# Last FFN down projection with tokens on TensorE's stationary side, and its norm along the free axis

## The diff under test

The last FFN's down projection is turned round. The hidden activations become the stationary operand and the weights move, 512 features at a time, so that the output has tokens on the partitions. Its norm is a sum along the free axis, and the output leaves as rows of tokens.

- The two prompt tiles (128 tokens each) take, for each of the 22 hidden blocks, three float32r products in two halves of 512 features.
- The 64 sample tokens (`C_TILE`) take two plain float32 products per hidden block, one for each half of the features; the two halves write PSUM partitions 0 to 63 and 64 to 127. Their activations are copied to `HC` by GpSimd.
- The residual `X` is turned into token rows by 24 transposes during the up projection (`turn_x`), and kept by ScalarE (`keep_x`).
- Weights come as 22 DMAs of 512 KB into six buffers, each split into high and low parts.
- For the last four hidden blocks the order is by token tile: each tile is finished and normed (`last_norm`) while the next is multiplied; the sample tile is the last. Its two halves' sums of squares are added by one small matmul.

The core of the diff:

```diff
+LAST_AT = AT_DOWN[1]
+LATE, LATE_KEPT = 6, 4
+TURNED_BY = [8, 11, 14]
...
+        XT = place("XT", [P, C_TILE, D_MODEL], F32, states_home)
+        XC = place("XC", [P, D_MODEL // 2], F32, states_home + size([P, 2 * D_MODEL]))
+        GAIN_ROW = place("GAIN_ROW", [P, D_MODEL], F32, states_home + size([P, 5 * D_MODEL // 2]))
+        GAIN_C = place("GAIN_C", [P, D_MODEL // 2], F32, states_home + size([P, 7 * D_MODEL // 2]))
+        HC = place("HC", [P, FT, N_SAMPLE], F32, y_at)
+        YT = place("YT", [P, C_TILE, D_MODEL], F32, xh_at)
+        YC = place("YC", [P, D_MODEL // 2], F32, xh_at + size([P, 2 * D_MODEL]))
...
+        LATE_RAW = [RAW[slot][:, 0:D_MODEL] for slot in kept] + [RAW_TAIL[:, :], RAW_XL[:, :], RAW_G[:, :]]
+        LATE_LO = [WL[slot][:, D_MODEL:] for slot in kept] + [WH[1][:, D_MODEL:], LO_XL[:, :], LO_G[:, :]]
+        LATE_HI = [WH[slot][:, 0:D_MODEL] for slot in kept] + [WH[2][:, D_MODEL:], HI_XL[:, :], HI_Y[:, :]]
...
+        def last_bank(t):
+
+            return PS[:, 4, :] if t == C_TILE else PS[:, 6 - 4 * t:8 - 4 * t, :].rearrange("p b n -> p (b n)")
+
+        BOTH_SUM = PS[:, 0, 0:1]
...
-            for g in range(KT // 2):
-                sp.wait_ge(y_done.sem, y_done.at(g))
-                own = slice(2 * g, 2 * g + 2)
-                sp.dma_start(io["y"][:, own, :], X[:, own, 0:N_PROMPT + N_SAMPLE]).then_inc(out_sem, 16)
-            sp.wait_ge(out_sem, 16 * KT // 2)
+            for i in range(FT):
+                if i < LATE:
+                    sp.wait_ge(products.sem, products.at(PR_UP[1] + FT - 3 + min(i, 2), DEPTH - 1))
+                    if i == LATE - 1:
+                        sp.wait_ge(h_lo.sem, h_lo.at(2 * FT - 1, DEPTH - 1))
+                        sp.wait_ge(h_kept, FT)
+                else:
+                    sp.wait_ge(late_used, i - LATE + 1)
+                sp.dma_start(LATE_RAW[i % LATE], io["w_last"][i]).then_inc(late_in[i % LATE], 16)
+            for t in range(C_TILE):
+                sp.wait_ge(y_done[t], 1)
+                sp.dma_start(io["y"][tcols(t), :], XT[:, t, :]).then_inc(out_sem, 16)
+            sp.wait_ge(y_done[C_TILE], 1)
+            for k in range(2):
+                sp.dma_start(io["y"][N_PROMPT:N_PROMPT + N_SAMPLE, k * D_MODEL // 2:(k + 1) * D_MODEL // 2],
+                             XC[k * N_SAMPLE:(k + 1) * N_SAMPLE, :]).then_inc(out_sem, 16)
+            sp.wait_ge(out_sem, 16 * (C_TILE + 2))
...
+            for c in range(FT):
+                pool.wait_ge(h_full.sem, h_full.at(FT + c, DEPTH - 1))
+                pool.tensor_copy(HC[:, c, :], HF[c % 2][:, N_PROMPT:N_PROMPT + N_SAMPLE]).then_inc(h_kept, 1)
...
+            def keep_x(g):
+
+                if g == 0:
+                    act.wait_ge(states_out.sem, states_out.at(1, DEPTH - 1))
+                act.wait_ge(turned_x, g + 1)
+                if g < C_TILE:
+                    act.activation(XT[:, g, :], PS[:, 6:8, :].rearrange("p b n -> p (b n)"), ACT.Copy).then_inc(kept_x, 1)
+                    return
+                for k in range(2):
+                    own = slice(k * N_SAMPLE, (k + 1) * N_SAMPLE)
+                    ins = act.activation(XC[own, :], PS[own, 6 + k, :], ACT.Copy)
+                ins.then_inc(kept_x, 1)
+
+            def late_high(i):
+
+                act.wait_ge(late_in[i % LATE], 16 * (i // LATE + 1))
+                act.activation(LATE_HI[i % LATE], LATE_RAW[i % LATE], ACT.Copy).then_inc(late_hi, 1)
+
+            def last_norm(t):
+
+                act.wait_ge(last_done, t + 1)
+                width = D_MODEL // 2 if t == C_TILE else D_MODEL
+                if t > 0:
+                    act.wait_ge(last_root, t)
+                act.activation(SQT[:, 0:width], last_bank(t), ACT.Square, accum_out=SSQ[:, t, 0:1]).then_inc(last_sq, 1)
+                total = SSQ[:, t, 0:1]
+                if t == C_TILE:
+                    act.wait_ge(last_pair, 1)
+                    total = BOTH_SUM
+                else:
+                    act.wait_ge(last_sq, t + 1)
+                act.activation(RC[:, 0, t:t + 1], total, ACT.Sqrt, bias=EPSC[:, 1:2], scale=4.0 / D_MODEL).then_inc(last_root, 1)
+
+            def last_down():
+
+                for i in range(2, FT):
+                    late_high(i)
+                for t in range(TT):
+                    last_norm(t)
...
-                if nxt[0] == DEPTH:
-                    dve.wait_ge(y_root.sem, y_root.at(j, layer))
-                    dve.reciprocal(RC[:, 1, :], RC[:, 0, :]).then_inc(y_inv.sem, 1)
-                    dve.wait_ge(y_rows.sem, y_rows.at(j, layer))
-                    for g in range(KT // 2):
-                        own = slice(2 * g, 2 * g + 2)
-                        row = Y_ROWS[:, 0:n].unsqueeze(1).to_broadcast([P, 2, n])
-                        dve.wait_ge(y_copied.sem, y_copied.at(j * KT + 2 * g + 1, layer))
-                        ch.step(dve.tensor_tensor(Y[:, own, 0:n], Y[:, own, 0:n], row, ALU.mult))
-                        dve.tensor_tensor(X[:, own, 0:n], X[:, own, 0:n], Y[:, own, 0:n], ALU.add).then_inc(y_done.sem, 1)
-                    return
...
+            def late_low(i):
+
+                dve.wait_ge(late_hi, i + 1)
+                dve.tensor_tensor(LATE_LO[i % LATE], LATE_RAW[i % LATE], LATE_HI[i % LATE].bitcast(F32),
+                                  ALU.subtract).then_inc(late_lo, 1)
+
+            def last_norm(t):
+
+                y, x, g = ((YC[:, :], XC[:, :], GAIN_C[:, :]) if t == C_TILE else (YT[:, t, :], XT[:, t, :], GAIN_ROW[:, :]))
+                dve.wait_ge(last_sq, t + 1)
+                ch.step(dve.tensor_tensor(y, last_bank(t), g, ALU.mult))
+                dve.wait_ge(last_root, t + 1)
+                dve.reciprocal(RC[:, 1, t:t + 1], RC[:, 0, t:t + 1]).then_inc(last_inv, 1)
+                dve.wait_ge(last_inv, t + 1)
+                dve.scalar_tensor_tensor(x, y, RC[:, 1, t:t + 1], x, ALU.mult, ALU.add).then_inc(y_done[t], 1)
+
+            def last_down():
+
+                for i in range(2, FT):
+                    late_low(i)
+                dve.wait_ge(last_in, 16 * 4)
+                dve.wait_ge(kept_x, TT)
+                for t in range(TT):
+                    last_norm(t)
...
+                        if (layer, s, half) == (DEPTH - 1, 1, 1) and c in TURNED_BY:
+                            turn_x(TURNED_BY.index(c))
...
+                def turn_x(g):
+
+                    if g == 0:
+                        pe.wait_ge(x_new.sem, x_new.at(2 * len(X_GROUPS) - 1, layer))
+                    else:
+                        pe.wait_ge(kept_x, g)
+                    flat_x = X[:, :, :].rearrange("p m t -> p (m t)")
+                    for m in range(KT):
+                        at = m * T + (g * P if g < C_TILE else N_PROMPT - N_SAMPLE * (m // 4))
+                        ins = pe.transpose(PS[:, 6 + m // 4, (m % 4) * P:(m % 4 + 1) * P], flat_x[:, at:at + P], mask("ident"))
+                    ins.then_inc(turned_x, 1)
+
                 for c in range(2, N_UP):
                     up_chunk(c)
+                if (layer, s) == (DEPTH - 1, 1):
+                    last_down()
+                    return
...
+            def last_products(f, t):
+
+                first, last, half = f == 0, f == FT - 1, D_MODEL // 2
+                raw, hi, lo = LATE_RAW[f % LATE], LATE_HI[f % LATE], LATE_LO[f % LATE]
+                if t == C_TILE:
+                    for k in range(2):
+                        ins = pe.matmul(last_bank(t)[k * N_SAMPLE:(k + 1) * N_SAMPLE], HC[:, f, :], raw[:, k * half:(k + 1) * half],
+                                        start=first, stop=last)
+                    return ins
+                for n, (x, w) in enumerate(((HH, hi), (HL, hi), (HH, lo))):
+                    for k in range(2):
+                        ins = pe.matmul(last_bank(t)[:, k * half:(k + 1) * half], x[:, f, tcols(t)], w[:, k * half:(k + 1) * half],
+                                        start=first and n == 0, stop=last and n == 2)
+                return ins
+
+            def last_down():
+
+                def ready(f):
+                    pe.wait_ge(late_lo, f + 1)
+                    pe.wait_ge(h_lo.sem, h_lo.at(FT + f, DEPTH - 1))
+                    pe.wait_ge(h_kept, f + 1)
+
+                pe.wait_ge(kept_x, TT)
+                for first in range(0, FT - LATE_KEPT, 2):
+                    for f in range(first, first + 2):
+                        ready(f)
+                        for t in range(C_TILE):
+                            if f == 0 and t == 1:
+                                pe.wait_ge(up_scaled.sem, up_scaled.at(2 * FT - 3, DEPTH - 1))
+                            last_products(f, t)
+                    if first == 0:
+                        pe.wait_ge(up_scaled.sem, up_scaled.at(2 * FT - 2, DEPTH - 1))
+                    for f in range(first, first + 2):
+                        last_products(f, C_TILE).then_inc(late_used, 1)
```

(120 more changed lines are left out.)

## What the kernel has to compute

```python
def rms_norm(x, gain):
    y = x * lax.rsqrt(jnp.mean(x * x, axis=-1, keepdims=True) + 1e-6)
    return y * gain
def swiglu(x, w_gate, w_up, w_down):          # 1024 -> 2816 -> 1024
    return (jax.nn.silu(x @ w_gate) * (x @ w_up)) @ w_down
...
x = x + 0.5 * rms_norm(swiglu(rms_norm(x, ng[4]), ffn2_gate[l], ffn2_up[l], ffn2_down[l]), ng[5])
```

## The kernel as it stood

| | before |
|---|---|
| time, median of 3 runs | 1387.92 us (1387.49 to 1389.53) |
| profiled execution: its own time | 1390.4 us |
| profiled execution: span in the trace | 1388.6 us |
| TensorE matmul busy | 1369.5 us (99%) |
| TensorE weight load busy | 1344.1 us (97%) |
| VectorE busy | 859.2 us (62%) |
| ScalarE busy | 638.6 us (46%) |
| mean DMA traffic | 138 GB/s |
| chain that ended last, TensorE's share | 91% |

### One profiled run, no edit

One profiled execution on the slowest core, in us unless ns is written; L12 is line 12 of the kernel. 1 busy time (PEld: TensorE's weight loads), 2 busy tenths in 40 slices (PEclk: granted clock), 3 DMA queues, 4 the chain that ended last, 5 costly groups with the idle time before them and its releaser, 6 DMA issues.

```text
span 1388.6 us, 24998 instructions
## 1 busy us (share of the span) xinstructions
PE 1369.5 (99%) x10608; PEld 1344.1 (97%) x10608; DVE 859.2 (62%) x1529; ACT 638.6 (46%) x1027; POOL 38.1 (3%) x163
## 2 busy tenths in 40 slices
PE   9999999999999999999999999999999999999997
PEld 9999999989999999999999999999899999999997
DVE  6655533798796855543376555337987967555433
ACT  6443343593634544333354443336836355444332
POOL 0000000120000000000000000001200000000000
PEclk9999999999999999999999999999999999999998
DMA  7544344423126344434435443444222263444342
GB/s 239 203 147 152 121 135 141 151 92 98 62 92 210 120 137 150 152 114 146 164 124 199 137 150 124 146 138 140 92 98 71 83 221 122 152 152 152 126 148 99
DMA packets 50335, 190.98 MB, mean 138 GB/s; under 512 B 6224, under 2 KB 8784, under 8 KB 49712
## 3 DMA queue, kind: packets, MB, share of 16 engines
q1 hardware_dynamic: 49616, 184.26, 39.6%
q0 software_dynamic: 608, 5.12, 0.9%
HBM read 182.92 MB, written 6.43 MB: 136 GB/s over the span
## 4 chain that ended last, share of the span: by engine, by line
PE 91%; DVE 4%; ACT 3%; issue 1%; DMA 0%; SPq 0%; ACTq 0%; DVEq 0%
PE PS L1646 26%; PE PS L1647 26%; PE PS L1648 26%; PE PS L1686 2%; PE PS L1691 2%; PE PS L1687 2%; PE PS L1853 2%; DVE WL L1139 1%; DVE CV L1301 1%; PE PS L1851 1%; PE PS L1965 1%; PE PS L1984 0%; PE PS L1702 0%; DMA RAW<-in_w_up 0%; ACT VS L954 0%
## 5 line engine op out<-in xcount | busy, mean ns | idle before, releaser
L1646 PE MATMUL PS<-XH,WH 128*128 128x336 f32 (+1 forms) x1728 | 550.2, 318 | 0.2 <-DVE WL L1139 0.2
L1648 PE MATMUL PS<-XH,WL 128*128 128x336 f32 (+1 forms) x1728 | 543.5, 315 | 0.3 <-issue 0.3
L1647 PE MATMUL PS<-XL,WH 128*128 128x336 f32 (+1 forms) x1728 | 543.1, 314 | 0.0
L1139 DVE TENSOR_TENSOR WL<-RAW,WH 128x1024 fp32r<-128x1024 f32 (+1 forms) x308 | 393.5, 1301 | 192.9 <-ACT WH L790 192.5
L790 ACT ACTIVATE WH<-RAW 128x1024 fp32r<-128x1024 f32 (+1 forms) x308 | 339.0, 1120 | 217.1 <-DMA RAW<-in_w_down 171.3
L1646 PEld LDWEIGHTS PS<-XH,WH 128*128 128x128 f32 x1728 | 325.5, 188 | 4.5 <-issue 3.3
L1647 PEld LDWEIGHTS PS<-XL,WH 128*128 128x128 f32 x1728 | 325.8, 189 | 0.4
L1648 PEld LDWEIGHTS PS<-XH,WL 128*128 128x128 f32 x1728 | 325.4, 188 | 0.5 <-issue 0.5
L1646 PE MATMUL PS<-HH,WH 128*128 128x336 f32 (+1 forms) x704 | 221.4, 314 | 0.0
L1647 PE MATMUL PS<-HL,WH 128*128 128x336 f32 (+1 forms) x704 | 221.2, 314 | 0.0
L1648 PE MATMUL PS<-HH,WL 128*128 128x336 f32 (+1 forms) x704 | 221.1, 314 | 0.0
(11 more groups left out here) (292 smaller groups left out, 1212.1 us busy)
## 6 DMA issues: line engine op xcount, KB each, us to landing
RAW<-in_w_up SPq DMA_DIRECT2D x172, 512.0 KB, 4.4
RAW<-in_w_down SPq DMA_DIRECT2D x64, 704.0 KB, 4.1
RAW<-in_w_in SPq DMA_DIRECT2D x56, 512.0 KB, 4.3
RAW<-in_w_out SPq DMA_DIRECT2D x16, 512.0 KB, 4.4
SEQ_S<-in_states SPq DMA_DIRECT2D x2, 2048.0 KB, 10.2
out_state_s<-SEQ_S POOLq DMA_DIRECT2D x2, 2048.0 KB, 8.4
RAW<-in_w_up SPq DMA_DIRECT2D x8, 256.0 KB, 5.5
X<-in_x SPq DMA_DIRECT2D x8, 168.0 KB, 4.8
```

The source lines that it names most:

```text
L1139: dve.tensor_tensor(WL[slot][:, cols], RAW[slot][:, cols], WH[slot][:, cols].bitcast(F32), ALU.subtract).then_inc(split_lo.sem, 1)
L1646: pe.matmul(out, wh, xh, start=first, stop=False)
L1647: pe.matmul(out, wh, xl, start=False, stop=False)
L1648: return pe.matmul(out, wl, xh, start=False, stop=last)
```

## Timing with the edit

Change in run time: +0.20%.

The changed kernel takes 1391.35 us (median of 13 runs, 1389.52 to 1392.64) where the kernel before took 1388.35 us in the same series (13 runs): a ratio of 1.0020, 95% interval 1.0013 to 1.0027, so 1.8 to 3.7 us slower. The profiled execution of the changed kernel took 1389.52 us, with a span of 1387.7 us. It is the quickest of its 13 runs and the profiled one of before (1390.4 us) lies above all 13 of its kernel, so the two spans must not be subtracted; stages of the two traces can be. Most of what sets the spans apart lies ahead of the change: the trace before ran at a granted clock of 0.50 (1.2 GHz) in two short stretches, where the trace after has 1.00, and the same work took 4.35 and 4.41 us there instead of 2.87 both times, 3.0 us in all. TensorE had been busy before the clock fell and stayed so (6.00 of the 6.00 us from 366 to 372 us).

What follows compares the result with a forecast made beforehand. TensorE was taken to bound the kernel at the last down projection; terms of 59.9 + 20 + 3 + 2.5 + 5.5 = 90.9 us against 89.0, 2 us more, gave 1390 us, range 1383 to 1400.

Steps and rivals of the forecast that it cites:

- five terms: Last down projection and tail: prompt 59.9, sample 20, transposes 3, form switches 2.5, tail 5.5 us; sum 90.9 against 89.0.
- Prompt: Last down projection: 264 float32r products of 512 columns at 0.227 us each, together 59.9 us.
- fixed cost: Each 320-column product in the last down projection: 0.013 us of its 0.1465 us does not depend on columns.
- Sample: Last down projection: 22 pairs of plain float32 products, about 0.46 us a record, take 20 us if halves run side by side.
- the slow outcome: Sample's products in the last down projection: the halves don't overlap, 18 us more, 1408 us; slower overall had chance 0.37.
- Changes of form: Last down projection: some 19 switches each way between float32 and float32r, about 0.1 us gap going back, 2 to 3 us.
- 24 [transposes]: Turning the residual into token rows: 24 transposes take 3 us, judged from three that lasted 0.54 us, drain included.
- Tail: After the last product: two tiles are normed under the next one's products, leaving about 5.5 us, last store included.
- no lasting wait: Weights of the last down projection: 512 KB needed in about 3.7 us, near 142 GB/s where 131 flowed before.
- the 89.0 of the forecast: Kernel before, last down projection and tail: 77.37 us of products plus 11.63 us of tail, 89.0 us together.

## Looking back

### Why the prediction was right

The forecast was 1390 us, no difference that matters, from a sum of five terms that came out 2 us slower; the kernel took 1391.35 us, 3.0 us slower, a ratio of 1.0020 (1.0013 to 1.0027). The loss is small but clear of noise.

**Main cause.** TensorE bounds the stage before and after, and the turned projection needs more of its time, all of it for the 64 sample tokens. Before, the projection took 77.9 us; by their share of the columns the 64 of 320 tokens cost a fifth of it, 15.6 us, and 62.3 us fall to the prompt. After, the prompt's 264 products of 512 columns take 264 x 0.2333 = 61.6 us, hardly less, and the other 22.2 us of 83.8 are the sample's. With the sample's products left out for 18 of the 22 hidden blocks the kernel took 1371.62 us instead of 1391.35 us, and the stage 17.2 us less, one wait of 1.1 us for weights included. The sample's 22.2 us have two parts: its plain float32 products, each as long as four passes over its columns where three float32r products did the work before (44 steps of 0.43 us for two products side by side, 18.9 us), and the changes between full-width float32r products and 64-column float32 products, nine there and back and a tenth that only goes there, to which the remaining 3.3 us fall. Turning the residual by 24 transposes adds 2.6 us to the 5.9 us that the projection lost, and 5.8 us are won back in the tail: 2.7 us by the two traces, 3.0 us timed.

**Prompt: "512 columns would take 0.227 us, together 59.9 us". It was 61.6 us, 1.7 us more.** The forecast took 0.013 us of the time of a 320-column product for a fixed cost. There is nearly none: by the timeline of the kernel before, the 528 products of its down projection start 0.147 us apart, from the first to the last,

```profile
1299.09 0.31 PE L1646 MATMUL PS<-HH,WH 128*128 128x320 f32 x1
...
1376.66 0.31 PE L1648 MATMUL PS<-HH,WL 128*128 128x320 f32 x1
```

and 512 columns took 0.233 us, 0.46 us per thousand columns in both. Fewer, longer products for the same columns save next to nothing here.

**Sample: "if the two halves also run side by side, 22 pairs take 20 us". It was 18.9 us.** The condition held. With the second half put into the first one's column group for 21 of 22 blocks, the eight records that serve two hidden blocks took 3.58 us instead of 1.87 and the kernel 1406.88 us, which is the slow outcome that the prediction priced at 1408 us. The Trainium skill, "TensorEngine Tiling (Array Packing)", section "Key Properties", says that different tiles can load weights and multiply in parallel; this run agrees, and so do the weight loads of the changed kernel, which come in pairs, one for each half. The Trainium skill, "FP8 and Floating Point Precision", section "TensorE Precision Notes", gives true FP32 four passes through the array; two records of 0.43 us, each the time of two passes over 512 columns at one column per cycle of 2.4 GHz, agree.

**Changes of form: "some 19 switches each way make 2 to 3 us". They made 3.3 us.** When the sample's products came after every hidden block instead of every second one, nothing else changed, the stage grew by 3.1 us for nine more changes there and back, and the kernel took 1395.31 us. The Trainium skill, "TensorEngine Tiling (Array Packing)", section "Key Properties", says that changing the tiling mode drains TensorE; the 0.34 us for going there and back agree in kind, but no run here separates the change of width from that of number type.

**"I put 24 [transposes] at 3 us". They took 2.6 us**, read from three chunks of the up projection that became 0.87 us longer each.

**Tail: "about 5.5 us". It was 5.83 us**, and for the reason given, that two tiles are normed under the products of the next. With all norms held back until the last product the tail was 11.58 us, where it had been 11.63 us before the change, and the kernel took 1396.49 us. By the traces before and after, VectorE's scaling and adding after the last product shrank from 6.44 to 0.75 us; what precedes it became 0.7 us shorter with the sum along the free axis, and the last store, which the forecast took over at 2.7 us, 0.6 us longer.

**"I expect no lasting wait" for weights: right.** With most of the sample's products left out TensorE took a hidden block in 2.80 us instead of 3.83, and there was still only one wait of 1.1 us in the whole stage.

The terms add up to 61.6 + 18.9 + 2.6 + 3.3 + 5.8 = 92.2 us where 90.9 was forecast. They are compared with 89.5 us, not the 89.0 of the forecast, whose window began 0.5 us after the first product. Apart from the fixed cost per product, the mechanism of each term held. That the sum came so close is partly luck: three terms were too low (the prompt by 1.7 us, the changes of form by 0.8, the tail by 0.3) and two too high (the sample by 1.1, the transposes by 0.4). One question stays open: no run shows whether three float32r products for the sample, side by side, would be cheaper than plain float32.

### What to carry to other kernels

When a product is turned round, price it in columns times passes, not in instructions: the full tiles came out even, and the remainder tile (64 tokens) decided, by its number of passes and by the changes of array form around it. The changes should therefore be few, with long stretches between them. The gain of finishing output tiles one by one is that their epilogue runs under the next tile's products; keep that gain apart from the layout when you explain a time. Here one changed wait was enough to test it.

### What the runs showed of the hardware that was not expected

- A float32r product cost 0.46 us per thousand columns at the full granted clock (0.147 us for 320, 0.233 us for 512), 9 to 10% more than the 0.417 us that one column per cycle at 2.4 GHz would give, while two plain float32 records side by side took 0.43 us, within 1% of two passes over 512 columns at that rate (0.427 us). No run here explains the difference.
- Changing between full-width float32r products and 64-column float32 products cost about 0.34 us for both ways, 0.15 us in the float32 records and 0.19 us in the float32r records (nine more changes there and back: 3.1 us). Whether the width or the number type costs it, no run shows.
- The granted clock fell to 0.50 in two short stretches of the trace before (near 368 and 1062 us) while TensorE was busy without a gap. The same stretch of work took 4.35 and 4.41 us there and 2.87 us both times in the trace after, at a granted clock of 1.00: 3.0 us in all, as much as the change costs.
